# Splitting the low part of each weight piece between VectorE and GpSimd

## The chip, the core and the metric

The kernel runs on one core of a Trainium2 chip. The time is device microseconds of one execution; before the change it is 1758.84 us, the median of three runs (1754.0 to 1760.53). The engines are TensorE (PE, and PEld for its weight loads), VectorE (DVE), ScalarE (ACT), GpSimd (POOL) and SyncE (SP), which issues the DMAs here.

## What is computed

A decoder trunk of two layers for 256 tokens of width 1024, all in float32. Cut to the parts that matter:

```python
for layer in range(DEPTH):                      # 2 layers
    h = rms_norm(x, attn_norm_g[layer])
    z = h @ w_in[layer]                         # conv module and sparse attention read z
    x = x + jnp.concatenate([conv_out, attn_out], axis=-1) @ w_out[layer]
    h = rms_norm(x, ffn_norm_g[layer])
    if layer % 2 == 0:                          # dense SwiGLU, hidden width 2816
        x = x + swiglu(h, dense_w1[i], dense_w3[i], dense_w2[i])
    else:                                       # top 2 of 8 experts, hidden width 3584
        x = x + moe_swiglu(h, router_w[i], moe_w1[i], moe_w3[i], moe_w2[i])
```

`swiglu(h, w1, w3, w2)` is `(silu(h @ w1) * (h @ w3)) @ w2`.

## The kernel before

The weights of the dense stage and of the experts are streamed as pieces of 128 partitions x 2048 float32 columns (1 MB). SyncE loads each into one of seven places of a buffer (`ring`, `raw(t)`). To keep float32 accuracy at TensorE's faster format, each piece is split in two: ScalarE copies it to `w_hi` in the fp32r format (`high_part`, L458), and VectorE computes what that leaves over, `w_lo = raw - w_hi` (`low_part`, L680). Both have three buffers (`SPLIT = 3`). TensorE then multiplies the activations, split in the same way, in three matmuls per tile: high with high, high with low, low with high. For the experts these are L1291 to L1293 (the up products e1 and e3) and L1313 to L1315 (the down product e2), each piece 12 matmuls of 512 columns; in the dense stage L1208 to L1210 (48 matmuls of 256 columns a piece) and L1224 to L1226.

The dense stage has 33 pieces (d1, d3, d2 of eleven groups). The expert loop runs eight times here, with 42 pieces an expert: seven chunks of up to six pieces (two each of e1, e3 and, one chunk behind, e2). Between them TensorE transposes the activations of a chunk (L1301), and at the end of an expert it gathers the next expert's tokens (L1263) and scatters the result back (L1355, L1356).

All engines run programs of their own, in order, tied by semaphores. The high part of piece t waits for the piece's DMA and for `w_used` of piece t - 3 (TensorE has finished with that buffer). The low part waits for the high part. TensorE waits for the low part of each piece (`w_lo_ready`), and so does SyncE before it refills the piece's place in the ring, seven pieces later. VectorE's queue holds other work between the low parts: the product of the two up results (`act`, L981), the low part of the transposed activations (`actT_lo`, L965), the selection of tokens (L938, L939), and at the end of an expert `xe_lo` (L944), `ye_lo` (L994) and four additions to x (`add_to_x`, L675); the next expert's first low part stands behind these. ScalarE has high parts of the same kind and the sigmoid products between its copies.

GpSimd has little to do: it fills constants at the start, computes powers for the norms (L414, L417, L420, L430) and one product of 1024 columns per layer (L426). In the attention VectorE adds up the taps of a convolution (`conv_taps`, L704), each an operation with two operands in SBUF.

Of the kernel before, what the change touches and what calls it, by code (L numbers as in the profile page):

```python
# [6 lines left out]
BANK = 512  # L7
ALU = mybir.AluOpType
# [9 lines left out]
def hymba_trunk(nc, x, w_in, cmp_k_w1, cmp_v_w1, w_out, dense_w1, dense_w3, dense_w2,  # L18
# [41 lines left out]


    SLOTS, SLOT, PIECE, RAW, SPLIT = 4, 8 * BANK, 4 * BANK, 7, 3
    DG = 2 * P
    NDG = FD // DG
    assert FD % DG == 0
# [23 lines left out]
    with ctx:  # L89
# [3 lines left out]
        def sem(name):  # L93
            return ctx.enter_context(nc.semaphore(name))
# [137 lines left out]
            sem("yn_ready"), sem("conv_mix"))  # L232
        wo_psum, x_ready = sem("wo_psum"), sem("x_ready")
        w_hi_ready, w_lo_ready, w_used = sem("w_hi_ready"), sem("w_lo_ready"), sem("w_used")
        hTs_hi, hTs_ready = sem("hTs_hi"), sem("hTs_ready")
        dsg_ready, dact_ready, dact_hi_ready, dact_lo_ready = (
            sem("dsg_ready"), sem("dact_ready"), sem("dact_hi_ready"), sem("dact_lo_ready"))
# [82 lines left out]
        @block.sync  # L320
        def _(sp):
            for i in range(NT):
                sp.dma_start(x_sb[:, i, :], x[i * P:(i + 1) * P, :]).then_inc(x_loaded, 16)
            tenant = {}
            for key in stream:
                if key in slot_of:
                    n = slot_of[key]
                    parts, dst, arrived = (2 * (n % SLOTS), 2 * (n % SLOTS) + 1), slot(n), slot_arrived[n % SLOTS]
                else:
                    t = piece_of[key]  # L330
                    parts, dst, arrived = (t % RAW,), raw(t), piece_arrived[t % RAW]
                for before_it in dict.fromkeys(tenant[q] for q in parts if q in tenant):
                    sp.wait_ge(*last_read(before_it))
                tenant.update({q: key for q in parts})
                src, k, m = source(*key)
                sp.dma_start(dst[:, 0:k * m].rearrange("p (k n) -> p k n", k=k), src).then_inc(arrived, 16)

            def stream_expert(j, e, first):

                w1 = moe_w1[e].rearrange("(k p) n -> p k n", p=P)  # L340
                w3 = moe_w3[e].rearrange("(k p) n -> p k n", p=P)
                w2 = moe_w2[e].rearrange("(k p) n -> p k n", p=P)
                for m, (kind, c, half) in enumerate(expert_stream):
                    t = BASE + m
                    if first and m < RAW:
                        for before_it in dict.fromkeys([tenant[t % RAW]]):
                            sp.wait_ge(*last_read(before_it))
                    else:
                        sp.wait_ge(w_lo_ready, j * XS + (t - RAW + 1))
                    if kind == "e2":  # L350
                        src = w2[:, c * FB + 2 * half:c * FB + 2 * half + 2, :]
                        dst = raw(t).rearrange("p (k n) -> p k n", k=2)
                    else:
                        src = (w1 if kind == "e1" else w3)[:, 4 * half:4 * half + 4, c * BANK:(c + 1) * BANK]
                        dst = raw(t).rearrange("p (k n) -> p k n", k=4)
                    sp.dma_start(dst, src).then_inc(piece_arrived[t % RAW], 16)

            stream_expert(0, 0, True)
            with sp.Fori(1, E) as j:
                stream_expert(j, j, False)  # L360
            sp.wait_ge(trips_ready, 1)
            trips = sp.value_load(trips_i[0:1, 0:1], min_val=E, max_val=PASSES * E)
            with sp.If(trips > E):
                with sp.Fori(E, PASSES * E) as j:
                    stream_expert(j, j - E, False)

            sp.wait_ge(trips_done, 1)
            for i in range(NT):
                sp.dma_start(out[i * P:(i + 1) * P, :], x_sb[:, i, :]).then_inc(stored, 16)
            sp.wait_ge(stored, 16 * NT)  # L370
# [3 lines left out]
        def _(pl):  # L374
# [31 lines left out]
            nc.gpsimd.memset(u[:, :, 0:PAD], 0.0).then_inc(pads_ready, 1)  # L406
            nc.gpsimd.memset(cp[:], 0.0).then_inc(pads_ready, 1)

            for l in range(L):
                for m in (2 * l, 2 * l + 1):  # L410
                    if m % 2 == 0:
                        for i in range(NT):
                            pl.wait_ge(ms_ready, NT * m + i + 1)
                            nc.gpsimd.tensor_tensor(rms[:, i:i + 1], ss[:, i:i + 1], minus_half[:, 0:1],  # L414
                                                    ALU.pow).then_inc(rms_ready, 1)
                        pl.wait_ge(stat_ready, l + 1)
                        nc.gpsimd.tensor_tensor(rstat[:], stat[:], minus_half[:], ALU.pow).then_inc(rstat_ready, 1)  # L417
                        pl.wait_ge(rstat_ready, l + 1)
                        pl.wait_ge(cstat_ready, l + 1)
                        nc.gpsimd.tensor_tensor(cstat[0:MC, 1:2], cstat[0:MC, 0:1], minus_half[0:MC, 0:1],  # L420
                                                ALU.pow).then_inc(rcstat_ready, 1)
                    else:
                        pl.wait_ge(rcstat_ready, l + 1)

                        pl.wait_ge(centred_ready, 2 * (l + 1))
                        nc.gpsimd.tensor_tensor(u[:, :, PAD:], y[:], y[:], ALU.mult).then_inc(squares_ready, 1)  # L426
                        pl.wait_ge(squares_ready, l + 1)
                        for i in range(NT):
                            pl.wait_ge(ms_ready, NT * m + i + 1)
                            nc.gpsimd.tensor_tensor(rms[:, i:i + 1], ss[:, i:i + 1], minus_half[:, 0:1],  # L430
                                                    ALU.pow).then_inc(rms_ready, 1)


        @block.scalar
# [198 lines left out]
        def _(dv):  # L633
# [43 lines left out]
            def low_part(t, j=0):  # L677

                dv.wait_ge(w_hi_ready, j * XS + (t + 1))
                V.tensor_tensor(w_lo[t % SPLIT][:], raw(t), w_hi[t % SPLIT][:].bitcast(F32),  # L680
                                ALU.subtract).then_inc(w_lo_ready, 1)

            conv_n = [0]
            TAP_A, TAP_B = 20, 26
# [323 lines left out]
        def _(pe):  # L1008
# [20 lines left out]
            for l in range(L):  # L1029
# [163 lines left out]
                if l == 0:  # L1193
# [3 lines left out]
                    def up(kind, g):  # L1197

                        t = piece_of[kind, 0, g]
                        pe.wait_ge(w_lo_ready, t + 1)  # L1200
                        if g >= 2:
                            pe.wait_ge(dact_ready, g - 1)
                        hi, lo = split_views(t, KD)
                        for f in range(2):
                            dst = bank[(4 if kind == "d1" else 6) + g % 2][:, f * S:(f + 1) * S]
                            c = slice(f * P, (f + 1) * P)
                            for k in range(KD):
                                T.matmul(dst, hi[:, k, c], hT_hi[:, k, :], start=(k == 0), stop=False)  # L1208
                                T.matmul(dst, hi[:, k, c], hT_lo[:, k, :], start=False, stop=False)  # L1209
                                last = T.matmul(dst, lo[:, k, c], hT_hi[:, k, :], start=False, stop=(k == KD - 1))  # L1210
                        last.then_inc(w_used, 1)

                    def down(g):
                        t = piece_of["d2", 0, g]
                        pe.wait_ge(w_lo_ready, t + 1)
                        pe.wait_ge(dact_lo_ready, g + 1)
                        hi, lo = split_views(t, 2)
                        for f in range(2):
                            first, end = g == 0 and f == 0, g == NDG - 1 and f == 1
                            for n in range(NH):  # L1220
                                c = slice(n * BANK, (n + 1) * BANK)
                                for i in range(NT):
                                    dst, r = bank[2 * n + i][:], slice(i * P, (i + 1) * P)
                                    T.matmul(dst, dact_hi[:, f, r], hi[:, f, c], start=first, stop=False)  # L1224
                                    T.matmul(dst, dact_hi[:, f, r], lo[:, f, c], start=False, stop=False)
                                    last = T.matmul(dst, dact_lo[:, f, r], hi[:, f, c], start=False, stop=end)  # L1226
                        last.then_inc(w_used, 1)
# [48 lines left out]
            with pe.Fori(0, trips) as j:  # L1276
                def split_piece(kind, c, half, k):

                    t = BASE + xplace[kind, c, half]
                    pe.wait_ge(w_lo_ready, j * XS + (t + 1))  # L1280
                    return split_views(t, k)

                def up(kind, c):
# [128 lines left out]
```

## Time and profile before

| | |
|---|---|
| Median of three runs | 1758.84 us (1754.0 to 1760.53) |
| Profiled execution, span | 1754.1 us |
| Mean granted TensorE clock | 0.930 |
| DMA moved | 425.91 MB, 243 GB/s on average |
| First attention, dense stage, second attention, expert loop | about 0 to 225, 225 to 425, 425 to 668, 668 to 1754 us |

The span is the time from the first to the last instruction of one profiled execution, which is another execution than the three timed ones. "Busy" of TensorE is modelled, since its matmuls overlap. A low number of microseconds before "<-" says how long an engine stood idle and the name behind it who released it.

### The profile page before, as it was taken

What the parts mean: (1) busy time and instruction counts of PE and PEld (TensorE: products, weight loads), DVE (VectorE), ACT (ScalarE), POOL (GpSimd) and SP (SyncE); (2) the same over time, 40 slices, a digit from 0 to 9 for tenths busy, and PEclk for the clock granted to TensorE, in tenths of its full rate; (3) what the DMA queues carried; (4) which work ended last, traced back from release to release, by engine and by line L of the source; (5) the groups of instructions that cost most, each with busy time, mean ns of one, the idle gap of its engine ahead of it and who ended that gap; (6) DMA issues with size and microseconds to landing.
All of it is one profiled execution on the core that took longest, in us unless ns stands there. A gap on an engine that the chain in (4) does not pass through costs nothing.

```text
span 1754.1 us, 19671 instructions
## 1 busy us (share of the span) xinstructions
PE 1597.4 (91%) x7268; PEld 1250.2 (71%) x7268; DVE 1221.5 (70%) x1202; ACT 911.2 (52%) x816; POOL 21.6 (1%) x37
## 2 busy tenths in 40 slices
PE   6979879997986888998998998998998998998997
PEld 5544379996754357886886886886886886886886
DVE  3866254443676437887887886886886886896885
ACT  1113243342003416766766775775775775775773
POOL 1010000000000000000000000000000000000000
PEclk9967889998996788999998999998999998998998
DMA  6500095525250036996996996996996996996992
GB/s 227 192 27 1 0 330 176 190 96 192 75 169 24 0 120 239 358 380 252 363 380 231 363 379 233 365 378 233 371 375 245 372 361 229 375 360 237 365 360 91
DMA packets 199355, 425.91 MB, mean 243 GB/s; under 512 B 7314, under 2 KB 40338, under 8 KB 199316
## 3 DMA queue, kind: packets, MB, share of 16 engines
q1 hardware_dynamic: 198000, 424.89, 67.3%
q10 hardware_dynamic: 1316, 0.49, 0.1%
q8 instruction: 25, 0.41, 0.1%
q14 instruction: 14, 0.11, 0.0%
HBM read 424.31 MB, written 1.05 MB: 242 GB/s over the span
## 4 chain that ended last, share of the span: by engine, by line
PE 87%; DVE 7%; issue 2%; ACT 2%; DMA 1%; POOL 0%; DVEq 0%; SPq 0%; POOLq 0%; ACTq 0%
PE bank L1291 12%; PE bank L1292 12%; PE bank L1293 12%; PE bank L1026 8%; PE bank L1313 6%; PE bank L1314 6%; PE bank L1315 6%; PE bank L1208 2%; PE bank L1210 2%; PE bank L1209 2%; PE bank L1189 2%; PE bank L1263 2%; PE bank L1148 2%; PE bank L1066 2%; PE bank L1301 1%
## 5 line engine op out<-in xcount | busy, mean ns | idle before, releaser
L680 DVE TENSOR_TENSOR w_lo<-ring,w_hi 128x2048 fp32r<-128x2048 f32 x369 | 842.5, 2290 | 202.4 <-ACT w_hi L458 201.1
L458 ACT CAST w_hi<-ring 128x2048 fp32r<-128x2048 f32 x369 | 703.2, 1912 | 306.2 <-PE bank L1293 182.4
L1291 PE MATMUL bank<-w_hi,xe_hi 128*128 128x512 f32 x896 | 363.3, 405 | 25.2 <-DVE w_lo L680 25.2
L1292 PE MATMUL bank<-w_lo,xe_hi 128*128 128x512 f32 x896 | 355.7, 397 | 0.0
L1293 PE MATMUL bank<-w_hi,xe_lo 128*128 128x512 f32 x896 | 355.4, 397 | 0.0
L1291 PEld LDWEIGHTS bank<-w_hi,xe_hi 128*128 128x128 f32 x896 | 172.2, 192 | 67.4 <-DVE w_lo L680 33.4
L1293 PEld LDWEIGHTS bank<-w_hi,xe_lo 128*128 128x128 f32 x896 | 172.2, 192 | 37.6
L1292 PEld LDWEIGHTS bank<-w_lo,xe_hi 128*128 128x128 f32 x896 | 172.6, 193 | 34.1
L1313 PE MATMUL bank<-w_hi,actT_hi 128*128 128x512 f32 x448 | 177.8, 397 | 11.8 <-DVE actT_lo L965 11.8
L1314 PE MATMUL bank<-w_lo,actT_hi 128*128 128x512 f32 x448 | 176.5, 394 | 0.0
L1315 PE MATMUL bank<-w_hi,actT_lo 128*128 128x512 f32 x448 | 176.3, 394 | 0.0
L1313 PEld LDWEIGHTS bank<-w_hi,actT_hi 128*128 128x128 f32 x448 | 85.3, 190 | 31.2 <-issue 13.7
L1208 PE MATMUL bank<-hT_hi,w_hi 128*128 128x256 f32 x352 | 100.7, 286 | 6.2 <-DVE w_lo L680 6.2
L1210 PE MATMUL bank<-hT_hi,w_lo 128*128 128x256 f32 x352 | 100.6, 286 | 0.0
L1209 PE MATMUL bank<-hT_lo,w_hi 128*128 128x256 f32 x352 | 100.6, 286 | 0.0
L1315 PEld LDWEIGHTS bank<-w_hi,actT_lo 128*128 128x128 f32 x448 | 85.3, 190 | 18.3
L1314 PEld LDWEIGHTS bank<-w_lo,actT_hi 128*128 128x128 f32 x448 | 85.3, 190 | 17.4
L704 DVE SCALAR_TENSOR_TENSOR arena<-arena,par 128x256 f32<-128x256 f32 x240 | 96.0, 475 | 0.0
L675 DVE TENSOR_TENSOR x_sb<-x_sb,bank 128x512 f32<-128x512 f32 x44 | 28.9, 685 | 77.3 <-PE bank L1189 59.7
L1208 PEld LDWEIGHTS bank<-hT_hi,w_hi 128*128 128x128 f32 x352 | 68.6, 195 | 6.7 <-issue 6.4
L1026 PE MATMUL bank<-ring,hT 128*128 128x512 f32 (+1 forms) x192 | 70.4, 528 | 0.0
L1209 PEld LDWEIGHTS bank<-hT_lo,w_hi 128*128 128x128 f32 x352 | 68.6, 195 | 0.3
(216 smaller groups left out, 1495.9 us busy)
## 6 DMA issues: line engine op xcount, KB each, us to landing
ring<-in_moe_w SPq DMA_DIRECT2D x336, 1024.0 KB, 6.7
ring<-in_dense_w SPq DMA_DIRECT2D x33, 1024.0 KB, 5.4
ring<-in_w_in SPq DMA_DIRECT2D x8, 2048.0 KB, 14.6
ring<-in_w_out SPq DMA_DIRECT2D x4, 2048.0 KB, 7.7
ring<-in_cmp_k_w SPq DMA_DIRECT2D x2, 2048.0 KB, 11.6
ring<-in_cmp_v_w SPq DMA_DIRECT2D x2, 2048.0 KB, 8.3
ring<-in_w_in SPq DMA_DIRECT2D x2, 1120.0 KB, 5.5
x_sb<-in_x SPq DMA_DIRECT2D x2, 512.0 KB, 4.7
```

Of the source, the lines that this page charges most:

```text
L458: nc.scalar.copy(w_hi[t % SPLIT][:], raw(t)).then_inc(w_hi_ready, 1)
L680: V.tensor_tensor(w_lo[t % SPLIT][:], raw(t), w_hi[t % SPLIT][:].bitcast(F32), ALU.subtract).then_inc(w_lo_ready, 1)
L1026: last = T.matmul(dst, lhs(k), rhs(k), start=(n == 0), stop=(n == len(chunks) - 1))
L1208: T.matmul(dst, hi[:, k, c], hT_hi[:, k, :], start=(k == 0), stop=False)
L1209: T.matmul(dst, hi[:, k, c], hT_lo[:, k, :], start=False, stop=False)
L1210: last = T.matmul(dst, lo[:, k, c], hT_hi[:, k, :], start=False, stop=(k == KD - 1))
L1291: T.matmul(dst, xe_hi[:, kk, :], hi[:, k, :], start=(kk == 0), stop=False)
L1292: T.matmul(dst, xe_hi[:, kk, :], lo[:, k, :], start=False, stop=False)
L1293: last = T.matmul(dst, xe_lo[:, kk, :], hi[:, k, :], start=False, stop=(kk == KD - 1))
L1313: T.matmul(dst, actT_hi[:, f], hi[:, k, r], start=first, stop=False)
L1314: T.matmul(dst, actT_hi[:, f], lo[:, k, r], start=False, stop=False)
L1315: last = T.matmul(dst, actT_lo[:, f], hi[:, k, r], start=False, stop=end)
```

## The change

GpSimd takes the last 512 of the 2048 columns of each low part, in the dense stage and in the expert loop, and VectorE keeps the first 1536. GpSimd's part has a semaphore of its own, `w_lo_pool_ready`; TensorE and SyncE wait for both where they waited for one. GpSimd gets the dense stage's 33 operations behind its work for layer 0, reads the number of expert trips, and then runs a loop of 42 operations an expert.

```diff
+    POOL_FROM = 3 * BANK
@@ sync: refill of a place (dense stage; the first pieces of the experts alike)
                     sp.wait_ge(*last_read(before_it))
+                    if before_it in piece_of:
+                        sp.wait_ge(w_lo_pool_ready, piece_of[before_it] + 1)
@@ sync: stream_expert
                         sp.wait_ge(w_lo_ready, j * XS + (t - RAW + 1))
+                        sp.wait_ge(w_lo_pool_ready, j * XS + (t - RAW + 1))
@@ gpsimd
+            def low_columns(t, j=0):
+
+                pl.wait_ge(w_hi_ready, j * XS + (t + 1))
+                nc.gpsimd.tensor_tensor(w_lo[t % SPLIT][:, POOL_FROM:], raw(t)[:, POOL_FROM:],
+                                        w_hi[t % SPLIT][:, POOL_FROM:].bitcast(F32),
+                                        ALU.subtract).then_inc(w_lo_pool_ready, 1)
+
...
+                if l == 0:
+                    for t in range(BASE):
+                        low_columns(t)
+
+            pl.wait_ge(trips_ready, 1)
+            trips = pl.value_load(trips_i[0:1, 0:1], min_val=E, max_val=PASSES * E)
+            with pl.Fori(0, trips) as j:
+                for m in range(XS):
+                    low_columns(BASE + m, j)
@@ vector: low_part
                 dv.wait_ge(w_hi_ready, j * XS + (t + 1))
-                V.tensor_tensor(w_lo[t % SPLIT][:], raw(t), w_hi[t % SPLIT][:].bitcast(F32),
-                                ALU.subtract).then_inc(w_lo_ready, 1)
+                V.tensor_tensor(w_lo[t % SPLIT][:, 0:POOL_FROM], raw(t)[:, 0:POOL_FROM],
+                                w_hi[t % SPLIT][:, 0:POOL_FROM].bitcast(F32), ALU.subtract).then_inc(w_lo_ready, 1)
@@ tensor: up and down of the dense stage
                         pe.wait_ge(w_lo_ready, t + 1)
+                        pe.wait_ge(w_lo_pool_ready, t + 1)
@@ tensor: split_piece of the expert loop
                     pe.wait_ge(w_lo_ready, j * XS + (t + 1))
+                    pe.wait_ge(w_lo_pool_ready, j * XS + (t + 1))
```

## Rows read from the trace of the kernel before

**Rows 1.** The page's engine shares (first line) and its chain that ended last, by engine.
```profile
PE 1597.4 (91%) x7268; PEld 1250.2 (71%) x7268; DVE 1221.5 (70%) x1202; ACT 911.2 (52%) x816; POOL 21.6 (1%) x37
...
PE 87%; DVE 7%; issue 2%; ACT 2%; DMA 1%; POOL 0%; DVEq 0%; SPq 0%; POOLq 0%; ACTq 0%
```

**Rows 2.** The page's costliest groups: busy us, mean ns of one, idle before, releaser.
```profile
L680 DVE TENSOR_TENSOR w_lo<-ring,w_hi 128x2048 fp32r<-128x2048 f32 x369 | 842.5, 2290 | 202.4 <-ACT w_hi L458 201.1
L458 ACT CAST w_hi<-ring 128x2048 fp32r<-128x2048 f32 x369 | 703.2, 1912 | 306.2 <-PE bank L1293 182.4 <-PE bank L1315 92.7 <-PE bank L1210 30.9
```

**Rows 3.** Windows over the second expert: length, busy by engine, granted clock, DMA share, GB/s.
```profile
804.50:822.50 18.00, 17.96 (x72) 14.53 (x73) 13.97 (x7) 11.51 (x8) 0.00 (x0) 0.91 0.88 311
822.50:907.25 84.75, 84.75 (x388) 70.09 (x387) 75.39 (x46) 62.64 (x42) 0.00 (x0) 1.00 1.01 373
```

**Rows 4.** Timeline, second expert, pieces 27 and 28: start us, us, engine, line.
```profile
877.25 1.92 ACT L458 CAST w_hi<-ring 128x2048 fp32r<-128x2048 f32 x1 [0.30 <-PE bank L1293]
...
879.20 2.29 DVE L680 TENSOR_TENSOR w_lo<-ring,w_hi 128x2048 fp32r<-128x2048 f32 x1 [0.30 <-ACT w_hi L458]
...
882.00 2.29 DVE L680 TENSOR_TENSOR w_lo<-ring,w_hi 128x2048 fp32r<-128x2048 f32 x1
...
882.49 0.39 PE L1313 MATMUL bank<-w_hi,actT_hi 128*128 128x512 f32 x1
...
885.21 0.39 PE L1291 MATMUL bank<-w_hi,xe_hi 128*128 128x512 f32 x1
```

**Rows 5.** Timeline, TensorE, second expert: first matmuls of pieces 6 and 36.
```profile
823.06 0.48 PE L1291 MATMUL bank<-w_hi,xe_hi 128*128 128x512 f32 x1
...
907.81 0.48 PE L1291 MATMUL bank<-w_hi,xe_hi 128*128 128x512 f32 x1
```

**Rows 6.** Waits, TensorE for the low part: us in total, times, longest us.
```profile
PE bank L1291 <- DVE w_lo L680: 25.2, 8, 3.5
...
PE bank L1208 <- DVE w_lo L680: 6.2, 1, 6.2
...
PE bank L1224 <- DVE w_lo L680: 4.9, 1, 4.9
```

**Rows 7.** Timeline: the second expert's first pieces, then its piece 5.
```profile
799.27 5.50 ACT L458 CAST w_hi<-ring 128x2048 fp32r<-128x2048 f32 x3
...
802.20 6.69 DVE L680 TENSOR_TENSOR w_lo<-ring,w_hi 128x2048 fp32r<-128x2048 f32 x3
...
804.54 0.79 PE L1291 MATMUL bank<-w_hi,xe_hi 128*128 128x512 f32 x1 [3.38 <-DVE w_lo L680]
...
817.51 2.29 DVE L680 TENSOR_TENSOR w_lo<-ring,w_hi 128x2048 fp32r<-128x2048 f32 x1 [1.41 <-ACT w_hi L458]
...
819.85 0.50 PE L1291 MATMUL bank<-w_hi,xe_hi 128*128 128x512 f32 x1
```

**Rows 8.** Groups by line: a VectorE operation of 512 columns, both operands in SBUF.
```profile
L836 DVE TENSOR_TENSOR hn<-hn,pscale 128x512 f32<-128x512 f32 x24 | 16.6, 692 | 0.8
```

**Rows 9.** Groups by line, GpSimd.
```profile
L426 POOL TENSOR_TENSOR arena<-arena 128x1024 f32<-128x1024 f32 x2 | 3.8, 1892 | 50.6 <-DVE arena L842 50.6
L430 POOL TENSOR_TENSOR rms<-ss,minus_half 128x1 f32<-128x1 f32 x4 | 2.2, 547 | 150.4 <-DVE ss L659 150.4
...
L407 POOL MEMSET cp<- 128x512 f32 x1 | 0.5, 528 | 0.0
...
L406 POOL MEMSET arena<- 128x120 f32 x1 | 0.2, 203 | 0.1
```

**Rows 10.** Timeline, a GpSimd power beside VectorE's taps; durations of all taps (min/median/max ns).
```profile
95.36 0.18 DVE L746 TENSOR_SCALAR stat<-stat 128x24 f32<-128x24 f32 x1
95.45 4.83 DVE L704 SCALAR_TENSOR_TENSOR arena<-arena,par 128x256 f32<-128x256 f32 x12
95.62 4.34 POOL L417 TENSOR_TENSOR rstat<-stat,minus_half 128x24 f32<-128x24 f32 x1 [85.05 <-DVE stat L746]
...
L704 DVE SCALAR_TENSOR_TENSOR arena<-arena,par x240: 467/475/481, 36.3 to 531.0; 128x256 f32<-128x256 f32 x120
```

More of the change, by code:

```diff
@@ L234, in hymba_trunk @@
         w_hi_ready, w_lo_ready, w_used = sem("w_hi_ready"), sem("w_lo_ready"), sem("w_used")
+        w_lo_pool_ready = sem("w_lo_pool_ready")
         hTs_hi, hTs_ready = sem("hTs_hi"), sem("hTs_ready")
@@ L347, in stream_expert @@
                             sp.wait_ge(*last_read(before_it))
+                            if before_it in piece_of:
+                                sp.wait_ge(w_lo_pool_ready, piece_of[before_it] + 1)
                     else:
                         sp.wait_ge(w_lo_ready, j * XS + (t - RAW + 1))
+                        sp.wait_ge(w_lo_pool_ready, j * XS + (t - RAW + 1))
                     if kind == "e2":
@@ L1215, in down @@
                         pe.wait_ge(w_lo_ready, t + 1)
+                        pe.wait_ge(w_lo_pool_ready, t + 1)
                         pe.wait_ge(dact_lo_ready, g + 1)
```

## The prediction

> **What bounds the kernel now.** I read the profile in this order: shares of the engines, chain that ended last, groups by line, windows over one expert, then the instructions in order of time at single places of that expert. The shares put TensorE first and GpSimd at 1% [rows 1]; the chain gives TensorE 87% of the span and VectorE 7%. VectorE's 70% looks like a load worth lightening, but a share says nothing about who waits. VectorE's own group, the low part, lost 202.4 us waiting, nearly all for ScalarE's high part; ScalarE's high part in turn waited 306.2 us, and the releasers listed for it are TensorE lines only, no DMA [rows 2]. So the ring runs TensorE, ScalarE, VectorE, TensorE, and TensorE is the one that others wait for.
>
> One expert (the second) shows two kinds of time [rows 3]. From 822.5 to 907.25 us TensorE is busy in all 84.75 us at the full granted clock (1.00), while VectorE has 75.39 us of work. The 18 us ahead of that hold the start of the expert, with a mean granted clock of 0.91. In the dense stage the same order holds with longer pieces (48 matmuls in an up piece).
>
> How much room the steady stretch has is read from single pieces [rows 4]. The high part of piece 27 (of 42, counted from 0) starts at 877.25 and its low part at 879.20, ending at 881.49; TensorE takes that piece at 882.49, 1.00 us later. Piece 28: low part ends 882.00 + 2.29 = 884.29, TensorE takes it at 885.21, 0.92 us later. A low part that is done earlier gives TensorE nothing there. TensorE's pace is the budget: piece 6 starts at 823.06, piece 36 at 907.81 [rows 5], 84.75 us for 30 pieces, 2.825 us each (2.72 us without the transposes that come once in six pieces [rows 4]).
>
> TensorE waits for a low part at ten places: before the first piece of each of the eight experts (25.2 us in all), and once at each end of the dense stage (6.2 and 4.9 us) [rows 6]. Only there can a faster low part pay. There is also a place with no room: piece 5, whose low part ends at 817.51 + 2.29 = 819.80 and which TensorE takes at 819.85 [rows 7].
>
> **The change, part by part.** VectorE's piece. 2048 columns take 2290 ns [rows 2], 512 columns of another operation of two SBUF operands 692 ns [rows 8]: 1.040 ns a column, so 1536 columns cost 2290 - 512 x 1.040 = 1757 ns, 0.53 us less. Three low parts in a row take 6.69 us [rows 7], a pitch of (6.69 - 2.29) / 2 = 2.20, so 0.09 us of each lies under the next.
>
> GpSimd's piece, 128x512 with two operands. Its only long operation of that kind is 128x1024 in 1892 ns [rows 9]. In proportion, 512 columns cost 0.946 us: the lower bound. A single column (a power) costs 547 ns; taking all of that as fixed gives 547 + 512 x (1892 - 547) / 1024 = 1.22 us: the upper bound. The two memsets, 120 and 512 columns in 203 and 528 ns, put the fixed part at 203 - 120 x 0.829 = 104 ns; with it, 104 + 512 x (1892 - 104) / 1024 = 1.00 us. I take 1.00, the value from the rows that differ in nothing but columns.
>
> What the two cost beside each other is the open term, for no row has a GpSimd operation that streams two operands beside a VectorE operation that does. Lower end: they run side by side, and the piece is done after VectorE's 1.76 us. The nearest row for that: a GpSimd power of 4.34 us at 95.62 us had twelve VectorE taps beside it, which read two SBUF operands each; they ran in 4.83 us, and no tap of all 240 took over 481 ns against a median of 475 [rows 10]. But that power works on 24 columns, so it reads very little. Upper end: one after the other. Then a piece needs 1.757 + 1.22 us and two changes of hand of some 0.1 us (the power starts at 95.62, its releaser ended at 95.36 + 0.18 = 95.54 [rows 10]), about 3.2 us. I take one after the other with the middle values, 1.757 - 0.09 + 1.00 + 0.10 = 2.77 us, since the change makes both engines stream, which the rows with the power don't show, and keep both ends.
>
> The Trainium skill, "SBUF — State Buffer", section "Who interferes with whom", says that a VectorE instruction with two SBUF inputs and a GpSimd instruction that reads SBUF exclude each other, the second waiting until the first is finished. Held for the whole instruction, that would have stopped the taps for most of the 4.34 us of that power, which it did not; whether it holds for a streaming operation no row here shows. By the row the sum is that of the first rival below, by the rule that of the second or of the forecast.
>
> With 2.77 us, place by place. Steady stretch: 2.77 is under the 2.825 that TensorE needs, so no queue builds up; each low part ends 2.77 - 2.29 = 0.48 us later, within the 0.92 to 1.00 us of room. Cost nothing. This cover is the whole point: were it gone, each 0.1 us over 2.825 costs 30 x 0.1 = 3 us an expert, 24 us in all.
>
> First piece of an expert: the first of three high parts starts at 799.27 and takes 1.91, so it is done at 801.18, while VectorE is still adding to x (one SBUF and one PSUM operand) until 802.20 [rows 2, 7]. GpSimd can work from 801.3 to 802.3, then VectorE from 802.3 to 804.08, where it now ends at 804.49. TensorE's 3.38 us of idle time [rows 7] becomes 2.97: -0.41 x 8 = -3.3 us. What is late next is the same low part, behind the same adds.
>
> Piece 5 of an expert: the two wake together, no room: +0.43 x 8 = +3.4 us.
>
> The two ends of the dense stage: the high part comes last there, so 2.77 for 2.29: +0.48 x 2 = +1.0 us. Elsewhere in the dense stage a piece lasts longer on TensorE and the change is hidden.
>
> Added waits. TensorE waits for a second semaphore at each of 369 pieces. Its 12 matmuls from 882.49 to 885.21 follow at 0.227 us across a wait as within a piece [rows 4], so a wait that is already met costs 0; upper bound 0.05 us (piece 5, from 819.80 to 819.85 [rows 7]), 369 x 0.05 = 18 us. SyncE waits twice before each refill; a ring place comes free 0.48 us later, and the high parts have no DMA among their releasers [rows 2]: 0. GpSimd's new operations stand ahead of layer 1's powers in its queue, but end with the dense stage, before those are due: 0.
>
> Sum: -3.3 + 3.4 + 1.0 = +1.1 us on a span of 1754.1, 1755.2. The profiled span is 4.7 us under the median of the runs (1758.84), and I carry that over: 1759.9.
>
> **The rivals.** Faster beside each other (no exclusion): the two run in parallel, each piece is done after 1.76 us. For it: the taps beside the power [rows 10]. Gain 0.53 us at the ten places, -5.3 us, nothing in the steady stretch: 1748.8 + 4.7 = 1753.5, still under 0.5%. To pass 0.5% it needs the clock too. TensorE starts an expert at the lower level, 1.2 GHz, after the gap, and the first stretch has a mean granted clock of 0.91 [rows 3], 0.09 x 18 = 1.6 us; without that at all eight, 13 us more, about 1740. Against it: 2.85 us of idle time would remain.
>
> Slower (the exclusive pair becomes the bound): VectorE and GpSimd in turn, with a change of hand each way that nothing hides: 1.757 + 1.00 + 2 x 0.11 = 2.98 us. It decides from 2.825 us a piece. Then 30 pieces cost 30 x 0.155 = 4.7 us an expert, piece 5 another 0.69, less 0.3 of room left and 0.2 at the first piece: 4.9 x 8 + 1.4 in the dense stage = 40 us, 1799. With GpSimd at 1.22 the piece needs 3.2 us, (30 x 0.375 + 0.9 - 0.3) x 8 + 2 = 97 us, 1856. For it: VectorE and GpSimd would be at 98% of the budget even by my own values. Against it: those same taps.
>
> The Trainium skill, "GPSIMD Engine Reference", section "Elementwise — side-by-side cycle accounting", has 4497 ns for a two-input operation of 2048 columns; a quarter of it is an estimate of 1.12 us, above my 1.00. With it the sum would be about 1775, on the slower side.
>
> **How the numbers follow.** 0.5% (8.8 us) is about what a measurement of this kernel can tell from no change. One after the other under the budget (1760, from 1756 to 1767): 0.33. Side by side (1753.5): 0.19, of which 0.03 falls below 1750. Over the budget: 0.40, from 1768 to 1856, half of it under 1795. Side by side and the clock with it, about 1745: 0.08. So faster 0.11, same 0.49, slower 0.40. The likeliest is 1760. The range leaves out some 0.1 at either end: 1749 to 1815. The likeliest case's own range is 1750 to 1767.
>
> **What would show it.** Right: GpSimd's operation shows about 1.0 us where it runs alone and 2.5 or more where it waits beside VectorE; VectorE's low part 1.76 us; TensorE still takes 30 pieces in 84.7 us; the idle time before an expert's first piece falls to about 3.0 us; piece 5 starts some 0.4 us late. Side by side: the low part 1.76 us and GpSimd 1.0 us at the same time. Slower: TensorE waiting for the GpSimd line or for a prolonged low part inside the steady stretch, 30 pieces in 87 us or more. I am wrong if a piece, both parts, takes over 2.83 us in the steady stretch, or if the added waits cost TensorE time at each piece.

## The result and the profile after

| | before | after |
|---|---|---|
| Median | 1758.84 us (1754.0 to 1760.99, 5 runs) | 1768.82 us (1768.05 to 1770.91, 5 runs) |
| Ratio | | 1.0057, interval 1.004 to 1.0073 |
| Profiled execution, span | 1754.1 us | 1768.1 us |
| Mean granted clock | 0.930 | 0.926 |

The kernel became 10.0 us slower, 0.57%: just past what can be told from no change. The time lies in the range, above the likeliest value of 1760 and above the likeliest case's own 1750 to 1767. It is within the slower rival's 1768 to 1856 by a microsecond, though that rival's mechanism is not what happened (below).

Shares of the engines and the chain that ended last, after, to be set beside [rows 1]:

```profile
PE 1607.8 (91%) x7268; PEld 1250.1 (71%) x7268; DVE 1133.4 (64%) x1202; ACT 911.0 (52%) x816; POOL 973.7 (55%) x406
...
POOL 40%; PE 35%; issue 17%; DVE 5%; ACT 1%; DMA 1%; POOLq 0%; SPq 0%; DVEq 0%; ACTq 0%
```

VectorE lost 88 us of work and GpSimd got 952. The chain now runs through GpSimd for 40% of the span, but a chain through an engine that is ready 0.3 us before it is needed costs nothing; the waits have to be asked. The costliest groups, beside [rows 2]:

```profile
L419 POOL TENSOR_TENSOR w_lo<-ring,w_hi 128x512 fp32r<-128x512 f32 x369 | 952.0, 2600 | 354.7 <-ACT w_hi L481 352.4
L703 DVE TENSOR_TENSOR w_lo<-ring,w_hi 128x1536 fp32r<-128x1536 f32 x369 | 738.9, 2014 | 291.0 <-ACT w_hi L481 289.8
```

GpSimd's 512 columns show 2600 ns and VectorE's 1536 show 2014: more than either takes alone (below). What TensorE waited for, beside [rows 6] (us in total, times, longest):

```profile
PE bank L1317 <- DVE w_lo L703: 22.5, 16, 3.9
...
PE bank L1232 <- POOL w_lo L419: 6.8, 1, 6.8
...
PE bank L1249 <- POOL w_lo L419: 5.5, 1, 5.5
...
PE bank L1317 <- POOL w_lo L419: 4.6, 8, 0.6
```

The dense ends cost 0.6 us more each. GpSimd is waited for at one piece of each expert (0.6 us, piece 5). VectorE's low part is now waited for 16 times, no longer 8: a place inside the stretch of 30 pieces has joined.

Where the 14.0 us between the two spans lie is worked out from the timelines of TensorE: the starts of the first matmul of pieces 0, 6 and 36 and of the last down-product matmul of each expert. The gap holds the scatter and the idle time (means of eight experts, seven gaps, us):

| kernel | pieces 0 to 6 | 6 to 36 | 36 to the end | gap to the next expert |
|---|---|---|---|---|
| before | 19.04 | 84.74 | 22.65 | 8.73 |
| after | 20.24 | 85.77 | 22.14 | 8.46 |

That is +1.20 x 8 = 9.6, +1.03 x 8 = 8.2, -0.51 x 8 = -4.1, -0.27 x 7 = -1.9, with +2.1 us ahead of the loop (1.2 of it the dense ends) and 0.1 behind it. The prediction had zero for the second column. The second expert's windows, two of after and one of before (length, busy by engine, granted clock, DMA share, GB/s; the shorter ones from the first scatter matmul to piece 6), beside [rows 3]:

```profile
803.77:829.57 25.80, 22.77 (x84) 17.60 (x85) 19.59 (x13) 17.07 (x12) 18.52 (x8) 0.80 0.66 226
829.57:915.29 85.72, 85.37 (x389) 69.93 (x388) 68.15 (x45) 62.64 (x43) 75.47 (x31) 1.00 1.01 367
```

```profile
799.06:823.06 24.00, 20.60 (x84) 16.40 (x85) 19.22 (x13) 17.09 (x12) 0.00 (x0) 0.93 0.68 243
```

In the long stretch the clock is full, so the +1.03 us there is lost time of another kind. At the start of the expert the mean clock is 0.80 instead of 0.93.

**Turns.** GpSimd after, second expert (start us, us): alone at piece 0, then pieces 5 to 7, 9 to 11, 9 to 12, and 21 with 22. Neighbours of one kind stand merged in one line, with their number behind the x.

```profile
805.95 1.28 POOL L419 TENSOR_TENSOR w_lo<-ring,w_hi 128x512 fp32r<-128x512 f32 x1 [11.17 <-ACT w_hi L481]
...
823.37 8.40 POOL L419 TENSOR_TENSOR w_lo<-ring,w_hi 128x512 fp32r<-128x512 f32 x3 [0.83 <-ACT w_hi L481]
...
834.62 8.41 POOL L419 TENSOR_TENSOR w_lo<-ring,w_hi 128x512 fp32r<-128x512 f32 x3
...
834.62 11.19 POOL L419 TENSOR_TENSOR w_lo<-ring,w_hi 128x512 fp32r<-128x512 f32 x4
...
868.96 4.12 POOL L419 TENSOR_TENSOR w_lo<-ring,w_hi 128x512 fp32r<-128x512 f32 x2 [0.26 <-ACT w_hi L481]
```

VectorE after: piece 5, pieces 10 to 12, the selections, pieces 22 to 24 and 24 to 26, `actT_lo`:

```profile
823.33 1.76 DVE L703 TENSOR_TENSOR w_lo<-ring,w_hi 128x1536 fp32r<-128x1536 f32 x1 [1.95 <-ACT w_hi L481]
...
837.29 1.81 DVE L703 TENSOR_TENSOR w_lo<-ring,w_hi 128x1536 fp32r<-128x1536 f32 x1 [0.36 <-ACT w_hi L481]
840.01 1.86 DVE L703 TENSOR_TENSOR w_lo<-ring,w_hi 128x1536 fp32r<-128x1536 f32 x1 [0.91 <-ACT w_hi L481]
842.73 1.92 DVE L703 TENSOR_TENSOR w_lo<-ring,w_hi 128x1536 fp32r<-128x1536 f32 x1 [0.85 <-ACT w_hi L481]
...
871.19 0.73 DVE L961 TENSOR_SCALAR sel<-iota_f,pos_tab 128x128 fp32r<-128x128 f32 x1
871.84 1.32 DVE L962 TENSOR_SCALAR sel_f<-iota_f,pos_tab 128x128 f32<-128x128 f32 x1
873.08 0.27 DVE L961 TENSOR_SCALAR sel<-iota_f,pos_tab 128x128 fp32r<-128x128 f32 x1
873.28 0.28 DVE L962 TENSOR_SCALAR sel_f<-iota_f,pos_tab 128x128 f32<-128x128 f32 x1
873.47 7.29 DVE L703 TENSOR_TENSOR w_lo<-ring,w_hi 128x1536 fp32r<-128x1536 f32 x3
...
877.91 8.37 DVE L703 TENSOR_TENSOR w_lo<-ring,w_hi 128x1536 fp32r<-128x1536 f32 x3
...
886.21 0.68 DVE L988 TENSOR_TENSOR actT_lo<-bank,actT_hi 128x512 fp32r<-128x512 f32 x1
```

In the steady pieces GpSimd's parts end at 834.62 + 8.41 = 843.03 and 834.62 + 11.19 = 845.81, 2.78 us apart: the forecast's 2.77, as a pace. VectorE's part takes 1.8 to 1.9, GpSimd's the rest. Piece 11 is done at 843.03 and TensorE takes it at 843.33 (below): 0.30 us of room is left where 0.92 to 1.00 was.

The loss comes from elsewhere. After the product `act` that stands behind piece 21, VectorE selects the next expert's tokens: four operations of one SBUF tensor each, 0.28 us apiece before. GpSimd's pieces 21 and 22 run without a pause from 868.96 to 868.96 + 4.12 = 873.08. The first selection ends at 871.92, 0.09 us behind GpSimd's piece 21 (871.83); the second at 873.16, 0.08 us behind its piece 22. So the low part of piece 22 starts at 873.47, 1.87 us after its high part (ScalarE's timeline: 871.60); before, it was 0.90 us. The order is then turned round: GpSimd goes first in pieces 22 to 28, and VectorE's low parts last 2.8 us (8.37 for three). The same place before, and the end of its piece 25 on TensorE:

```profile
865.17 0.28 DVE L938 TENSOR_SCALAR sel<-iota_f,pos_tab 128x128 fp32r<-128x128 f32 x1
865.36 0.28 DVE L939 TENSOR_SCALAR sel_f<-iota_f,pos_tab 128x128 f32<-128x128 f32 x1
...
865.95 6.86 DVE L680 TENSOR_TENSOR w_lo<-ring,w_hi 128x2048 fp32r<-128x2048 f32 x3
...
879.54 0.39 PE L1293 MATMUL bank<-w_hi,xe_lo 128*128 128x512 f32 x1
879.77 0.39 PE L1313 MATMUL bank<-w_hi,actT_hi 128*128 128x512 f32 x1
```

TensorE after: first matmuls of pieces 0, 5, 11 and 22, and the step from piece 25 to 26.

```profile
809.22 0.79 PE L1317 MATMUL bank<-w_hi,xe_hi 128*128 128x512 f32 x1 [2.45 <-DVE w_lo L703]
...
826.37 0.47 PE L1317 MATMUL bank<-w_hi,xe_hi 128*128 128x512 f32 x1 [0.58 <-POOL w_lo L419]
...
843.33 0.40 PE L1317 MATMUL bank<-w_hi,xe_hi 128*128 128x512 f32 x1
...
875.27 0.50 PE L1317 MATMUL bank<-w_hi,xe_hi 128*128 128x512 f32 x1 [0.19 <-DVE w_lo L703]
...
886.58 0.39 PE L1319 MATMUL bank<-w_hi,xe_lo 128*128 128x512 f32 x1
887.13 0.47 PE L1339 MATMUL bank<-w_hi,actT_hi 128*128 128x512 f32 x1 [0.16 <-issue]
```

Piece 26 is a down product: it needs `actT_lo`, which VectorE can start only at 886.21, behind its prolonged low parts. It follows 0.55 us behind the last matmul of piece 25, where before it was 0.23. Compared piece by piece with before (mean of eight experts), TensorE falls behind by 0.06 us up to piece 21, then 0.35 at piece 22, 0.14 at 23 and 24, 0.42 at 26 and 27, and 0.06 in the rest: 1.03.

### The profile page after: what moved, and what is told of

Same layout as the page of the kernel before. It is cut to its first block, busy times and chain, and to the rows that moved or that the text cites. A ratio compares the mean times of both kernels' runs of the same rounds, so it can differ in the third digit from the quotient of the medians.

```text
span 1768.1 us, 21094 instructions
## 1 busy us (share of the span) xinstructions
PE 1607.8 (91%) x7268; PEld 1250.1 (71%) x7268; DVE 1133.4 (64%) x1202; ACT 911.0 (52%) x816; POOL 973.7 (55%) x406
## 4 chain that ended last, share of the span: by engine, by line
POOL 40%; PE 35%; issue 17%; DVE 5%; ACT 1%; DMA 1%; POOLq 0%; SPq 0%; DVEq 0%; ACTq 0%
POOL w_lo L419 40%; PE bank L1049 8%; PE bank L1212 3%; PE bank L1232 2%; PE bank L1234 2%; PE bank L1233 2%; PE bank L1089 2%; PE bank L1171 2%; PE bank L1317 1%; PE bank L1319 1%; PE bank L1318 1%; PE bank L1249 1%; PE bank L1250 1%; PE bank L1251 1%; PE bank L1111 1%
## 5 line engine op out<-in xcount | busy, mean ns | idle before, releaser
L419 POOL TENSOR_TENSOR w_lo<-ring,w_hi 128x512 fp32r<-128x512 f32 x369 | 952.0, 2600 | 354.7 <-ACT w_hi L481 352.4
L703 DVE TENSOR_TENSOR w_lo<-ring,w_hi 128x1536 fp32r<-128x1536 f32 x369 | 738.9, 2014 | 291.0 <-ACT w_hi L481 289.8
L431 POOL TENSOR_TENSOR rstat<-stat,minus_half 128x24 f32<-128x24 f32 x2 | 8.7, 4341 | 166.3 <-DVE stat L769 166.3
```

Source lines behind the costliest of these rows:

```text
L419: nc.gpsimd.tensor_tensor(w_lo[t % SPLIT][:, POOL_FROM:], raw(t)[:, POOL_FROM:], w_hi[t % SPLIT][:, POOL_FROM:].bitcast(F32), ALU.subtract ...
L703: V.tensor_tensor(w_lo[t % SPLIT][:, 0:POOL_FROM], raw(t)[:, 0:POOL_FROM], w_hi[t % SPLIT][:, 0:POOL_FROM].bitcast(F32), ALU.subtract).the ...
```

## The experiments

The theory: VectorE and GpSimd take turns at less than the budget, the loss of 8.2 us arises at the selections and piece 22, that of piece 5 from GpSimd's later end, and the clock at the experts' boundaries adds or takes some us. Rivals: the added waits; GpSimd's writing rather than its reading; the steady pieces after all. Each result is a median, then its ratio to the kernel before, measured beside it, with a 95% interval. First GpSimd only passes the semaphore on, and VectorE computes all columns again:

```diff
-    POOL_FROM = 3 * BANK
+    POOL_FROM = 4 * BANK
...
-                nc.gpsimd.tensor_tensor(w_lo[t % SPLIT][:, POOL_FROM:], ...)
+                pl.nop().then_inc(w_lo_pool_ready, 1)
```

> VectorE computes all 2048 columns as before; GpSimd only counts the pieces, so that all added waits of TensorE, SyncE and GpSimd stay and the shared work is gone. Theory A (the two engines exclude each other, and the loss arises where the late low part meets no room, at pieces 5 and 22 to 27 of each expert): the time of before, 1758 to 1761 us, and pieces 6 to 36 in 84.7 us. Theory C (the second waits cost TensorE or SyncE time at each piece): it stays near the changed kernel, 1766 to 1770 us, pieces 6 to 36 in 85.4 us or more.

Measured 1763.24 us, 1.0026 (1.0016 to 1.0036), between the two expectations. Pieces 6 to 36 take 84.74 us, as before: the waits at each piece cost TensorE nothing. The profiled spans are 7.1 us apart (1761.2 and 1754.1), and 5.5 of that lie in the ends of the experts (piece 36 to the last): six of the eight take 23.7 us, at a lower clock, and two 22.1; before, three take 23.65 and five 22.0. Why the waits bring more such ends is not shown.

Next, GpSimd writes its columns but reads nothing (the last 512 columns of each low part are left out, as zeros):

```diff
+                pl.nop().then_inc(pool_seen, 1)
-                nc.gpsimd.tensor_tensor(w_lo[t % SPLIT][:, POOL_FROM:], ...)
+                nc.gpsimd.memset(w_lo[t % SPLIT][:, POOL_FROM:].bitcast(F32), 0.0).then_inc(w_lo_pool_ready, 1)
```

> GpSimd fills its 512 columns of the low part with zeros instead of computing them (that part of the result is left out), so it writes as much and reads nothing from SBUF; VectorE keeps 1536 columns. Theory A, if the exclusion is of the read side: VectorE's low part 1.75 us at every piece with none prolonged, pieces 6 to 36 in 84.7 us, and 1752 to 1757 us in all, under the kernel before. If GpSimd's work excludes VectorE's whatever it is, or if the waits cost: the low part is prolonged at many pieces and the time stays at 1765 to 1770 us.

Measured 1737.35 us, 0.9877 (0.986 to 0.9895), well below the 1752 to 1757 expected. Groups of this kernel:

```profile
L702 DVE TENSOR_TENSOR w_lo<-ring,w_hi 128x1536 fp32r<-128x1536 f32 x369 | 647.5, 1758 | 368.3 <-ACT w_hi L480 368.2
L420 POOL MEMSET w_lo<- 128x512 f32 x369 | 194.9, 528 | 1078.2 <-ACT w_hi L480 1078.2
...
L961 DVE TENSOR_SCALAR sel_f<-iota_f,pos_tab 128x128 f32<-128x128 f32 x18 | 7.9, 437 | 0.0
```

VectorE's low part takes 1758 ns beside a GpSimd that only writes, and none of the 369 over 1761. So writing does not hold that operation up, and what is left is GpSimd's reading. One of the four selections of each expert, with one SBUF tensor, is held up even by the write (630 ns for 279, which makes the mean of its line 437). The gap between experts is 7.83 us where before it was 8.36 at its shortest: the 0.53 us that a shorter low part frees, in full. Some 4 of the 21.5 us are such gaps (0.53 x 8), and the loop begins 3.6 us earlier (666.76 for 670.35). Most of the rest lies where the clock differs: in the profile's clock record the loop has 34 us at 1.2 GHz, where before it had 68. Half of the difference, 17 us, is an estimate from above, since time in which TensorE is idle gains nothing by it.

Then the selections are relieved: VectorE does the whole of piece 22, and GpSimd does the others as after.

```diff
+    WHOLE = (22,)
...
+                if t - BASE in WHOLE:
+                    pl.wait_ge(w_lo_pool_ready, j * XS + t)
+                    pl.nop().then_inc(w_lo_pool_ready, 1)
+                    return
...
+                upto = PIECE if t - BASE in WHOLE else POOL_FROM
```

> The changed kernel, but VectorE computes all columns of piece 22 of each expert and GpSimd sits that piece out, so nothing of GpSimd's runs beside the four token selections ahead of it. Theory A (the selections, one SBUF input each, wait for GpSimd's piece, 1.32 us instead of 0.28, and the delay runs on through pieces 22 to 27): the selections are back at 0.28 us, pieces 6 to 36 fall from 85.8 to 84.8 us, the time by 6 to 8 us to 1761 to 1763. Theory B (VectorE and GpSimd in turn are too slow on the whole, the place doesn't matter): at most 0.2 us an expert, 1767 to 1769.

Measured 1758.49 us, 0.9999 (0.9989 to 1.0008): 10.3 us less than after, with one piece in 42 changed, and below the 1761 to 1763 expected. VectorE behind piece 21, and a window from piece 6 to 36 of the second expert:

```profile
867.26 0.72 DVE L967 TENSOR_SCALAR sel<-iota_f,pos_tab 128x128 fp32r<-128x128 f32 x1
867.91 0.27 DVE L968 TENSOR_SCALAR sel_f<-iota_f,pos_tab 128x128 f32<-128x128 f32 x1
...
868.50 3.95 DVE L709 TENSOR_TENSOR w_lo<-ring,w_hi 128x2048 fp32r<-128x2048 f32 x2
```

```profile
825.67:910.65 84.98, 84.98 (x390) 70.13 (x388) 63.98 (x45) 62.71 (x43) 81.49 (x30) 1.00 1.01 370
```

Only the first selection is still held up, by the tail of piece 21. Of the 1.03 us an expert, 0.24 is left: GpSimd's part of piece 22, and what follows from it, cost 0.79 x 8 = 6.3 us. This run takes two things away at once, the hold-up of the second selection and GpSimd's turn ahead of VectorE at piece 22, and does not divide the 0.79 between them. The turn would have come without the hold-up: before, the four selections took 865.95 - 865.17 = 0.78 us, so from 871.19 on they would have ended at 871.97, an estimate, when GpSimd, done with piece 21 at 871.83, was already at piece 22. VectorE's low part could then have started at 873.08 rather than at 873.47. Most of what else came back lies at the boundaries (50.15 us from piece 36 to the next expert's piece 6, against 50.80 after), with 55 us at 1.2 GHz in the loop against 80.

With piece 5 taken back as well:

```diff
-    WHOLE = (22,)
+    WHOLE = (5, 22)
```

> The changed kernel with pieces 5 and 22 of each expert computed whole by VectorE. Theory A (the loss arises at these two places): piece 5 is taken 0.7 us earlier at each expert than in the changed kernel, pieces 0 to 6 shorter by that, pieces 6 to 36 in 84.9 us, and about 5 us below the kernel with piece 22 alone (1758.5): 1752 to 1755 us. Theory D (what is left of the difference is the length of the stretches at the lower clock, and a fraction of a us at one place does not add up): no clear difference from 1758.5, between 1754 and 1762.

Measured 1760.46 us, 0.9998 (0.9987 to 1.001). This missed theory A's 1752 to 1755 and lies in theory D's range. Piece 5 is on time, but now GpSimd goes first from piece 6 on (VectorE, then TensorE's piece 8, second expert):

```profile
824.73 7.79 DVE L709 TENSOR_TENSOR w_lo<-ring,w_hi 128x1536 fp32r<-128x1536 f32 x3
832.45 0.68 DVE L994 TENSOR_TENSOR actT_lo<-bank,actT_hi 128x512 fp32r<-128x512 f32 x1
```

```profile
833.37 0.47 PE L1345 MATMUL bank<-w_hi,actT_hi 128*128 128x512 f32 x1
```

Three low parts last 7.79 us; `actT_lo` stands behind them and the down product of piece 8 comes 0.30 us later, piece 9 another 0.10. Pieces 6 to 36 take 85.32 us: 0.34 of the 0.70 us gained at piece 5 is lost there. A low part handed over at one place changes who goes first at the next. What else keeps the total from falling lies at the boundaries: three of the eight ends take 23.7 us here, and none did with piece 22 alone.

The size of GpSimd's share, 256 columns instead of 512, and in a second kernel 1024 (`2 * BANK`):

```diff
-    POOL_FROM = 3 * BANK
+    POOL_FROM = 7 * BANK // 2
```

> GpSimd takes 256 columns, VectorE 1792. Theory A: a piece needs about 2.02 + 0.55 = 2.6 us, under the 2.825 us of TensorE; pieces 6 to 36 between 84.8 and 85.4 us since the selections are held up for a shorter time; 1756 to 1764 us. Theory B (pace): the loss is in proportion to what GpSimd does, half of the changed kernel's 10 us, 1763 to 1765.

> GpSimd takes 1024 columns, VectorE 1024. Theory A with the exclusion: 1.22 us of VectorE and some 2.1 us of GpSimd in turn are 3.3 us a piece, over the 2.825 us of TensorE, so TensorE waits at every piece: 30 pieces in 98 to 101 us, 1870 to 1910 us in all. If they work side by side: GpSimd's 2.1 to 2.6 us alone sets the piece, pieces 6 to 36 in 84.7 us, 1755 to 1770.

Measured 1759.38 us, 1.0007 (0.9995 to 1.002), and 1934.61 us, 1.0996 (1.0977 to 1.1015). GpSimd's operation by itself, of the kernels with 256, 512 and 1024 columns (ns min/median/max; the minimum is one that was not held up):

```profile
L419 POOL TENSOR_TENSOR w_lo<-ring,w_hi x369: 724/2581/2632, 227.3 to 1736.1; 128x256 fp32r<-128x256 f32 x185
```

```profile
L419 POOL TENSOR_TENSOR w_lo<-ring,w_hi x369: 1266/2813/2880, 227.4 to 1747.9; 128x512 fp32r<-128x512 f32 x185
```

```profile
L419 POOL TENSOR_TENSOR w_lo<-ring,w_hi x369: 2349/3381/3460, 226.8 to 1911.9; 128x1024 fp32r<-128x1024 f32 x185
```

(2349 - 724) / 768 = 2.12 ns a column and 0.18 us fixed, so 512 columns take 1.27 us. The Trainium skill, "GPSIMD Engine Reference", "Elementwise — side-by-side cycle accounting", has 4497 ns for 2048 columns, an estimate of 2.20 ns each. These rows agree.

With 256 columns pieces 6 to 36 take 84.72 us and piece 5 comes 0.41 us late. GpSimd goes first at piece 22 here too (its part of that piece, then VectorE's parts from piece 22 on):

```profile
869.12 0.85 POOL L419 TENSOR_TENSOR w_lo<-ring,w_hi 128x256 fp32r<-128x256 f32 x1
...
870.17 9.09 DVE L703 TENSOR_TENSOR w_lo<-ring,w_hi 128x1792 fp32r<-128x1792 f32 x4
```

The order is back after two or three pieces and TensorE loses nothing, with one selection of four held up (0.77 us). So the turned order costs nothing by itself. In it VectorE's parts follow each other at 2.48 us here and at 2.77 with 512 columns, of the 2.825 that TensorE needs: what is left over for `actT_lo` and the rest of VectorE's queue differs. That this decides is argued, not tested apart.

With 1024 columns, TensorE waits for GpSimd at piece after piece:

```profile
PE bank L1339 <- POOL w_lo L419: 40.7, 88, 1.6
PE bank L1317 <- POOL w_lo L419: 39.9, 116, 0.4
```

Thirty pieces take 103.0 us, 3.43 each: over the budget of 2.825 the service sets the pace, as the slower rival had it. The 1870 to 1910 expected fell short: three of the four selections of each expert now take 1.8 to 2.4 us, and piece 22 alone falls another 3.3 us behind.

GpSimd where VectorE is not yet free, and nowhere else: piece 0 of each expert, with VectorE waiting for GpSimd's part first and TensorE's waits as before.

```diff
             with pl.Fori(0, trips) as j:
-                for m in range(XS):
-                    low_columns(BASE + m, j)
+                t = BASE
+                pl.wait_ge(w_hi_ready, j * XS + (t + 1))
+                nc.gpsimd.tensor_tensor(w_lo[t % SPLIT][:, POOL_FROM:], ...).then_inc(w_lo_pool_ready, 1)
...
+                if t == BASE:
+                    dv.wait_ge(w_lo_pool_ready, j + 1)
```

> The kernel before, with GpSimd computing 512 columns of the first piece of each expert alone (VectorE, which is still adding to x then, waits for GpSimd before its 1536 columns); all else is VectorE's as before, the dense stage too. Theory A: the idle time ahead of the first piece falls by 0.5 us, nothing is lost at pieces 5 and 22, 1753 to 1757 us, 2 to 5 us under the kernel before. If the gain at the first piece is given back (a longer stretch at the lower clock, a later wait): no difference, 1758 to 1760.

Measured 1747.3 us, 0.9936 (0.9922 to 0.9951): faster than before and than after, and than the 1753 to 1757 expected. Its groups:

```profile
L695 DVE TENSOR_TENSOR w_lo<-ring,w_hi 128x1536 fp32r<-128x1536 f32 x8 | 14.1, 1757 | 2.4 <-POOL w_lo L440 2.3
L440 POOL TENSOR_TENSOR w_lo<-ring,w_hi 128x512 fp32r<-128x512 f32 x8 | 10.2, 1280 | 957.9 <-ACT w_hi L469 957.9
```

The gap shrinks by 0.17 us where the clock holds (8.19 for 8.36) and 0.35 on average; eight times that is 1.4 to 2.8 us, not 11.7. In the rest, the ends of the experts took 22.04 us instead of 22.65: all at the full clock. So the clock was tested by itself, with a memset ahead of the first selection that changes nothing in the loop but when it runs, in the kernel before (1024 columns, 0.91 us; then 2048, 1.77 us) and in the kernel with piece 0 (1024):

```diff
+            link(V.memset(hn_flat[:, 0:1024], 0.0))
             select(0)
```

> The kernel before with 1024 columns of zeros written by VectorE ahead of the first expert (about 1 us on the path, once); the change is not in it. If a shift is only a shift: 1759.5 to 1760.5 us. Theory D (where the gap between experts falls decides how long TensorE then runs at 1.2 GHz, so that a us moves the time by several, either way): the first piece of the first expert 1 us later, pieces 6 to 36 at 84.74 us in each expert, but the time off by 3 us or more from 1760.

> The kernel before with one more VectorE operation ahead of the selection of tokens, a memset of 2048 columns of a tile that nobody reads then (1024 columns in the run before this one). It changes nothing in the loop but the moment at which the loop's work falls. If the total moves by what the clock gives at the experts' boundaries, the stretch from piece 6 to piece 36 keeps its 84.75 us and the median goes anywhere from 1752 to 1769, not in proportion to the memset. If time were lost in proportion to the memset, the 1024 columns having given +7.7 us, these would give +15 us: 1774.

> GpSimd computes the last 512 columns of piece 0 of each expert only, and the memset of 1024 columns stands ahead of the selection of tokens. Without the memset this kernel was 11.7 us faster than before. If that gain is waiting taken away (0.35 us at seven boundaries and 0.6 us at the end of each expert) it stays whatever the memset does: 1747 to 1749. If most of it is time at the higher clock that came with the moment of the boundary, the memset changes it: about 1755, or 4 us under the kernel before, where 0.4 us are gained at eight places.

Measured: 1766.68 us, 1.004 (1.0027 to 1.0053), with one run at 1758.93, of which the trace is, and four from 1766.27 to 1767.11; 1769.8 us, 1.0065 (1.0052 to 1.0078); and 1762.22 us, 1.0013 (0.9993 to 1.0033), twelve runs from 1748.53 to 1767.98. The second expert of the 2048-column kernel, pieces 6 to 36 and from there to the end:

```profile
828.24:912.99 84.75, 84.75 (x390) 70.07 (x388) 75.36 (x45) 62.65 (x43) 0.00 (x0) 1.00 1.00 372
912.99:936.65 23.66, 22.18 (x110) 18.52 (x109) 13.52 (x10) 10.01 (x9) 0.00 (x0) 0.93 0.78 281
```

The steady stretch is untouched. In this kernel the end of every expert takes 23.65 us at a granted clock of 0.93, where before five of eight took 22.0 at 1.00. The time is not in proportion to the memset (+7.7 and +11.3 us). And the 11.7 us won with piece 0 are not a property of that edit: with a memset of 0.91 us in front they are gone in the median (1762.22 for 1758.53 before, not clear of the noise), and the twelve runs spread over 19 us, with mean clocks between 0.923 and 0.936. Both accounts written ahead of that run named one level, 1747 to 1749 or about 1755; it gave the spread instead. What in those runs differs at the start, so that they take one course or another, stays open.

## Why the prediction went as it did

**Turns at less than the budget.** In the steady pieces the mechanism of the likeliest case is the one that happened: exclusion (the side-by-side rival fell; only a GpSimd that doesn't read gives its 1758 ns, and then the total of 1737 is near the 1740 of that rival with the clock), 2.78 us a piece for 2.77, no time lost in pieces 7 to 20 beyond 0.06 us. The budget of 2.825 decides, as the run with 1024 columns shows from its other side.

**The terms of that sum** were off both ways. GpSimd alone takes 1.27 to 1.28 us, not 1.00: above the upper bound of 1.22. The row it was scaled from squares one tensor (both operands the same), so it doesn't tell what two tensors cost. VectorE's 1757 ns was exact. 1.757 + 1.27 = 3.03, yet a turn takes 2.78: some 0.25 us of the two lie beside each other, where the forecast had 0.09 of overlap and 0.10 of change of hand. The two errors, +0.27 and -0.26, cancel: that the pace came out right to 0.01 us is luck. The prediction used the same 2.77 as the time from the start of a piece to its end, and there it missed: pieces 11 and 12 take 843.03 - 840.01 = 3.02 and 845.81 - 842.73 = 3.08 us, since GpSimd is still at the piece before. Low parts end 0.73 to 0.79 us later than before, not 0.48.

**Piece 5**: forecast +0.43, measured +0.70 (0.58 of it a wait on the GpSimd line): the pair wakes together, and TensorE takes the piece 826.37 - 823.33 = 3.04 us after VectorE's start on it, where before it was 819.85 - 817.51 = 2.34 [rows 7]. +5.6 us, not +3.4.

**Dense ends**: forecast +0.48 each, measured 0.6 and 0.6.

**Added waits**: forecast 0, and the kernel with only the waits keeps 84.74 us.

**First piece**: forecast -0.41. GpSimd does take its part while VectorE still adds, but by itself it gives 0.17 us where the clock is the same (piece 0 alone), for its 1.28 us reach past the adds. In the kernel after, the idle time ahead of that piece fell to 2.45 us; the start of the expert then ran at 0.80 of the clock rather than 0.93, and pieces 0 to 6 took 1.20 us more, 0.70 of them piece 5. The other 0.50 is more than the gap before them gave back (0.27).

**What the prediction missed** is the step "Steady stretch ... Cost nothing". It asked whether the pair of low parts fits the budget, and not what else of VectorE meets GpSimd's reading. The queue listed ahead of it names the selection of tokens, which falls between pieces 21 and 22. With the selections there, partly held up, VectorE's low part comes last at piece 22, the order turns round, and `actT_lo` gets behind prolonged low parts: +8.2 us, of which piece 22 left whole gives back 6.3. The sum of +1.1 us became +10.0, and the range holds it because it reached to 1815 for a rival whose mechanism, a pair over the budget, did not happen; that too is luck.

The Trainium skill, "SBUF — State Buffer", "Who interferes with whom", the section that the prediction weighed, says too that VectorE's `tensor_scalar` can enter a mode with two ports and then contends with GpSimd, whichever is second waiting until the other is through. The trace agrees: 0.73 and 1.32 us for 0.28, each ending within 0.1 us behind GpSimd's piece; that the selections ran in that mode it does not show. The section's other half, that a two-input operation contends only with a GpSimd that reads, is borne out by the 1758 ns beside the memset.

**The clock** stood only in a rival's price. Between these two profiled spans it nearly cancels: beside piece 5 the starts of the experts lost 4.0 us, and their ends gained 4.1. At their places 8.2 us (pieces 6 to 36), 5.6 (piece 5) and 1.2 (dense ends) are shown as lost, and the gaps are 1.9 shorter: 13.1 of the 14.0 us between the spans. The difference of the medians, 10.0, has the clock in it as well, and the memsets show that this alone can make 8 to 11 us.

## What to carry to other kernels

Before work goes to GpSimd, list every VectorE operation that can fall beside it, the short one-input ones too, and ask of each who stands behind it; a pair that fits the budget on average can still turn round the order at one odd piece and stay turned round for several. Put such work where VectorE is busy with something else and the consumer idle (here it gave 1.4 to 2.8 us by itself), and size it by a row with as many distinct operands. Where a kernel loses clock at every boundary, test a gain of less than a per cent with a shift of a microsecond before believing it.

## What the runs showed of the hardware that was not expected

- A GpSimd operation of two distinct SBUF operands takes 2.12 ns a column and 0.18 us; the square of one tensor took 1.89 us for 1024 columns, against 2.35. The two differ in the output's format as well; which makes the difference is not shown.
- The exclusion isn't the sum of both: 3.03 us of work in 2.78 us a turn with 512 columns, 1.22 + 2.35 = 3.57 in 3.34 with 1024.
- A VectorE operation of 0.28 us with one SBUF tensor was held up to 1.32 us by a reading GpSimd, to 2.4 beside one of 1024 columns, and to 0.63 at most by one that writes.
- A memset of 0.91 us ahead of the loop gave 7.7 us more in the median, one of 1.77 us 11.3, with the steady stretch of the traced runs at 84.75 us as before.
